# x turned and projection weights chunked in memory, and idle products during the routing, in a hybrid attention and mixture-of-experts block

## What was changed

x comes to the chip a second time, turned (x_cols): channels on the partitions, one row of 16 KB for each partition, loaded in four parts of 4 KB rows. w_in is stored by chunks of 128 columns, each chunk with 8 KB rows for each partition, w_kvb and w_out likewise. The transposes of x are gone; ACT and DVE split x from SBUF, in four steps in place of eight. The constants for the bias are loaded first and converted by DVE, and the bias products come first on TensorE, four groups ahead of the products for k_b and v_b and two groups in the middle of them. The other constants are loaded in one transfer behind two chunks of weights. During the routing TensorE makes five products of 128 x 512 and one of 128 x 256 whose results nobody reads.

```diff
@@ -96,8 +96,6 @@
 
     x_v = x[0].rearrange("(a p) d -> p a d", p=P)
     out_v = out[0].rearrange("(a p) d -> p a d", p=P)
-    w_in_v = w_in[0].rearrange("(k p) c -> p k c", p=P)
-    w_out_v = w_out[0].rearrange("(c p) d -> p c d", p=P)
 
     w_gate_v = w_gate[0].rearrange("(i v u) (p k) f -> i v p u (k f)", v=2, u=2, k=KD)
     w_up_v = w_up[0].rearrange("(i v u) (p k) f -> i v p u (k f)", v=2, u=2, k=KD)
@@ -157,7 +155,7 @@
         max_i = sb("max_i", [P, 1], i32)
 
 
-        x_raw = xt_arena[:, :].rearrange("p (a d) -> p a d", a=TA)
+        x_cols_f32 = xt_arena[:, :].rearrange("p (k t) -> p k t", t=T)
         x1T = ot_arena[:, :].rearrange("p (k t) -> p k t", t=T)
         y_slots = xt_arena[:, 0:2048]
         oT = ot_arena[:, :].rearrange("p (k t) -> p k t", t=T)
@@ -394,15 +391,12 @@
 
         @block.sync
         def _(sp):
-            sp.dma_start(cst[:, 0:P], consts[:, 0:P]).then_inc(ident_in, 16)
+            sp.dma_start(oh_f32, consts[:, C_KEPT:C_END]).then_inc(oh_in, 16)
             for q in range(4):
-                sp.dma_start(x_raw[:, :, 512 * q:512 * q + 512],
-                             x_v[:, :, 512 * q:512 * q + 512]).then_inc(x_in[q], 16)
-                if q == 0:
-                    sp.dma_start(oh_f32, consts[:, C_KEPT:C_END]).then_inc(oh_in, 16)
+                sp.dma_start(xt_arena[:, 1024 * q:1024 * q + 1024],
+                             x_cols[:, 1024 * q:1024 * q + 1024]).then_inc(x_in[q], 16)
             for h in range(2):
-                sp.dma_start(wkvb[:, 8 * h:8 * h + 8, :],
-                             w_in_v[:, 8 * h:8 * h + 8, KVB0:KVB0 + 2 * P]).then_inc(kvb_in[h], 16)
+                sp.dma_start(ot_arena[:, CHUNK * h:CHUNK * h + CHUNK], w_kvb[h]).then_inc(kvb_in[h], 16)
 
             PROJECTED = (qb_mm, ka_mm, qa_mm, vt_mm)
 
@@ -413,12 +407,13 @@
                     if reuse:
                         sp.wait_ge(PROJECTED[c], s - 1)
                     slot = 4 * u + c
-                    sp.dma_start(ring[:, slot, :].rearrange("p (k c) -> p k c", c=P),
-                                 w_in_v[:, :, col:col + P * PAIRS][:, :, ds(P * s, P)]).then_inc(chunk_in[slot], 16)
+                    src = w_in[col // P:col // P + PAIRS, :, :][ds(s, 1), :, :]
+                    sp.dma_start(ring[:, slot, :], src.rearrange("o p n -> p (o n)")).then_inc(chunk_in[slot], 16)
+                    if reuse is False and c == 1:
+                        sp.dma_start(cst[:, :], consts[:, 0:C_KEPT]).then_inc(consts_in, 16)
 
             pair_chunks(0, 0, False)
-            sp.dma_start(cst[:, P:C_KEPT], consts[:, P:C_KEPT]).then_inc(consts_in, 16)
-            pair_chunks(1, 1, False)
+            pair_chunks(1, 1, None)
             with sp.Fori(1, PAIRS // 2) as i:
                 for u in range(2):
                     pair_chunks(2 * i + u, u, True)
@@ -449,13 +444,11 @@
             early_duo(10)
             for n in range(16):
                 slot = n % 8
-                dc, g = divmod(n, 4)
                 if n < 8:
                     sp.wait_ge(PROJECTED[n % 4], 7 + n // 4)
                 else:
                     sp.wait_ge(mix_mm, n - 7)
-                sp.dma_start(ring[:, slot, :].rearrange("p (c d) -> p c d", c=4),
-                             w_out_v[:, 4 * g:4 * g + 4, 512 * dc:512 * dc + 512]).then_inc(chunk_in[slot], 16)
+                sp.dma_start(ring[:, slot, :], w_out[n]).then_inc(chunk_in[slot], 16)
                 if n == 7:
                     sp.wait_ge(qa_mm, PAIRS)
                     for q in range(4):
@@ -544,9 +537,6 @@
             for part, src in enumerate((rel_hi, rel_mid, rel_lo)):
                 rows = slice(part * BUCKETS, (part + 1) * BUCKETS)
                 pool.tensor_copy(rel_parts[rows, :], src[rows, :]).then_inc(rel_ready, 1)
-            pool.wait_ge(rel_ready, 3)
-            pool.wait_ge(oh_in, 16)
-            pool.tensor_copy(oh_bf[:, :], oh_f32[0:96, :]).then_inc(rel_ready, 1)
 
             pool.wait_ge(bias_ready, 4)
             pool.wait_ge(bias_act, 2)
@@ -595,9 +585,9 @@
 
             act.dma_start(rel3[0:96, :], rel_bias).then_inc(rel_in, 16)
 
-            for g in range(8):
-                act.wait_ge(xt_mm, g + 1)
-                copy(x_hi[:, 2 * g:2 * g + 2, :].rearrange("p k t -> p (k t)"), bank[g][:, :]).then_inc(x_hi_ready, 1)
+            for q in range(4):
+                act.wait_ge(x_in[q], 16)
+                copy(x_hi[:, 4 * q:4 * q + 4, :], x_cols_f32[:, 4 * q:4 * q + 4, :]).then_inc(x_hi_ready, 1)
 
             def kvb_high_parts(h):
                 act.wait_ge(kvb_in[h], 16)
@@ -609,14 +599,14 @@
                 copy(w_hi(c), ring[:, 4 * u + c, :]).then_inc(hi_ready[c], 1)
 
             kvb_high_parts(0)
+            kvb_high_parts(1)
+            act.dma_start(sinks_sb, sinks[0].partition_broadcast(P)).then_inc(small_in, 16)
+            act.dma_start(small[:, 16:32], gains).then_inc(small_in, 16)
+            high_parts(0, 0, 0)
             for b in (4, 5):
                 act.wait_ge(bias_mm, b + 1)
                 copy(bias_b[:, :, 32 * b:32 * b + 32],
                      bank[b][:, :].rearrange("p (j h) -> p h j", h=HEADS)).then_inc(bias_act, 1)
-            kvb_high_parts(1)
-            act.dma_start(sinks_sb, sinks[0].partition_broadcast(P)).then_inc(small_in, 16)
-            act.dma_start(small[:, 16:32], gains).then_inc(small_in, 16)
-            high_parts(0, 0, 0)
             act.dma_start(small[:, 164:228], ln1_cols).then_inc(small_in, 16)
             act.dma_start(router_bias[:, 0:GROUPS], b_rg[0].partition_broadcast(P)).then_inc(small_in, 16)
             act.dma_start(router_bias[:, GROUPS:36],
@@ -637,6 +627,7 @@
             act.wait_ge(small_in, 16 * 5)
             act.wait_ge(pool_setup, 2)
             act.wait_ge(consts_in, 16)
+            act.wait_ge(x_lo_ready, 4)
             copy(incl_r, incl).then_inc(sp_hi_ready, 1)
             copy(ones_r, ones).then_inc(sp_hi_ready, 1)
             for ahead in (oa_raw, ob_raw, va_ready):
@@ -813,16 +804,21 @@
                 dve.wait_ge(semaphore, steps[0])
 
 
-            for g in range(8):
-                dve.wait_ge(x_hi_ready, g + 1)
-                dve.tensor_tensor(x_lo[:, 2 * g:2 * g + 2, :].rearrange("p k t -> p (k t)"), bank[g][:, :],
-                                  x_hi[:, 2 * g:2 * g + 2, :].rearrange("p k t -> p (k t)"),
-                                  ALU.subtract).then_inc(x_lo_ready, 1)
-            for b in range(4):
+            dve.wait_ge(oh_in, 16)
+            dve.tensor_copy(oh_bf[:, :], oh_f32[0:96, :]).then_inc(rel_ready, 1)
+            for q in range(4):
+                dve.wait_ge(x_hi_ready, q + 1)
+                dve.tensor_tensor(x_lo[:, 4 * q:4 * q + 4, :], x_cols_f32[:, 4 * q:4 * q + 4, :],
+                                  x_hi[:, 4 * q:4 * q + 4, :], ALU.subtract).then_inc(x_lo_ready, 1)
+
+            def bias_columns(b):
                 dve.wait_ge(bias_mm, b + 1)
                 dve.tensor_copy(bias_b[:, :, 32 * b:32 * b + 32],
                                 bank[b][:, :].rearrange("p (j h) -> p h j", h=HEADS)).then_inc(bias_ready, 1)
+
             for h in range(2):
+                for b in (2 * h, 2 * h + 1):
+                    bias_columns(b)
                 dve.wait_ge(kvb_hi_ready, h + 1)
                 dve.tensor_tensor(kvb_lo[:, h, :, :], wkvb[:, 8 * h:8 * h + 8, :], kvb_hi[:, h, :, :],
                                   ALU.subtract).then_inc(kvb_lo_ready, 1)
@@ -1200,34 +1196,27 @@
         def _(pe):
             mm = pe.matmul
 
-            pe.wait_ge(ident_in, 16)
-            for g in range(8):
-                if g % 2 == 0:
-                    pe.wait_ge(x_in[g // 2], 16)
-                for kk in range(2):
-                    for a in range(TA):
-                        k = 2 * g + kk
-                        last = pe.transpose(bank[g][:, T * kk + P * a:T * kk + P * a + P],
-                                            x_raw[:, a, P * k:P * k + P], ident)
-                last.then_inc(xt_mm, 1)
-
-            pe.wait_ge(rel_ready, 4)
-            for b in range(6):
-                pe.wait_ge(x_lo_ready, b + 1)
+            def bias_products(b):
                 for jj in range(32):
                     j = 32 * b + jj
                     last = mm(bank[b][:, 16 * jj:16 * jj + 16], oh_bf[:, 191 - j:319 - j], rel_parts[:, :],
                               start=True, stop=True)
                 last.then_inc(bias_mm, 1)
 
-            pe.wait_ge(x_lo_ready, 8)
+            pe.wait_ge(rel_ready, 4)
+            for b in range(4):
+                bias_products(b)
             for h in range(2):
                 pe.wait_ge(kvb_hi_ready, h + 1)
+                pe.wait_ge(x_lo_ready, 2 * h + 2)
                 for k in range(8 * h, 8 * h + 8):
                     for which in range(2):
                         to, cols = bank[6 + which][:, 0:T], slice(P * which, P * which + P)
```

(22 more changed lines are left out.)

## What the kernel has to compute

```python
proj = einsum('bsd,dc->bsc', x, w_in)             # 2048 -> 4352 columns
q_a, k_a, v_a, q_b, k_b, v_b = split(proj)        # 16 heads of 64; k_b, v_b: 2 heads
o_a = stick_breaking_attention(q_a, k_a, v_a)
o_b = sliding_window_sink_attention(q_b, k_b, v_b, rel_bias, sinks)
mixed = concatenate([rmsnorm(o_a, g_a), rmsnorm(o_b, g_b)])
h = layernorm(2 ** 0.25 * x + mixed @ w_out)
# routing: top 1 of 4 groups, then top 2 of its 8 experts, by softmax
hid = silu(h @ w_gate[e]) * (h @ w_up[e]) * gates # 32 experts, 2048 -> 512
out = layernorm(2 ** 0.25 * h + sum_e hid @ w_down[e])
```

## Baseline

| what | value |
|---|---|
| device time, median of 3 (lowest, highest) | 1290.84 us (1290.28, 1293.91) |
| profiled execution: time, span | 1291.37 us, 1289.4 us |
| busy in the span: PE, PEld, DVE, ACT, POOL | 75%, 45%, 29%, 22%, 4% |
| bytes moved by the DMA queues, mean rate | 463.00 MB, 359 GB/s |
| chain that ended last, by engine | DMA 49%, PE 45%, SPq 2% |
| PE busy in 10 to 20, 20 to 30, 30 to 40 us | 7.16, 10.00, 10.00 us |
| PE busy in 100 to 200, 200 to 300, 300 to 400 us | 100.00, 97.59, 93.15 us |
| DMA in 300 to 320, 340 to 350, 350 to 360 us | 161, 199, 385 GB/s |
| DMA in 374 to 375, 380 to 390, 390 to 400 us | 0, 403, 423 GB/s |
| DMA in 400 to 420, 420 to 440, 500 to 600 us | 420, 420, 428 GB/s |
| granted clock in 364 to 365, 366 to 375, 376 to 384 us | 1.00, 0.50, 1.00 |

### One profiled run, no edit

The page is one execution under the profiler, slowest core; times in us unless marked ns, Lnnn a source line. Parts: engine busy times, 40 slices in busy tenths (PEclk is TensorE's granted clock), DMA queues, the critical chain, the costliest instruction groups (busy, mean ns, idle before and its releaser), DMA issues.

```text
span 1289.4 us, 15811 instructions
## 1 busy us (share of the span) xinstructions
PE 962.3 (75%) x6501; PEld 577.7 (45%) x6501; DVE 379.1 (29%) x670; ACT 288.3 (22%) x481; POOL 51.8 (4%) x60
## 2 busy tenths in 40 slices
PE   7999999999979676468449645865685396458575
PEld 6999999978844142124114311521341143114221
DVE  5667677686342130021003000300300030003005
ACT  4776676773131010001001000100100010001012
POOL 1012111110000000000000000000000000000002
PEclk8999999999989797688779777986886797779778
DMA  9965558486679999999999999999999999999995
GB/s 285 231 159 131 131 131 262 163 346 218 253 322 421 425 426 428 427 429 427 429 429 426 429 429 426 429 430 427 428 430 427 428 429 427 428 429 426 428 418 191
DMA packets 113688, 463.00 MB, mean 359 GB/s; under 512 B 5088, under 2 KB 72928, under 8 KB 85488
## 3 DMA queue, kind: packets, MB, share of 16 engines
q1 hardware_dynamic: 112800, 462.33, 90.1%
q10 hardware_dynamic: 848, 0.09, 0.1%
HBM read 460.31 MB, written 2.10 MB: 359 GB/s over the span
## 4 chain that ended last, share of the span: by engine, by line
DMA 49%; PE 45%; SPq 2%; DVE 1%; issue 1%; ACT 1%; ACTq 0%; POOL 0%; DVEq 0%
DMA ring<-in_w_exp_up 31%; DMA ring<-in_w_exp_down 17%; PE bank L1500 10%; PE bank L1245 5%; PE bank L1246 5%; PE bank L1247 5%; PE bank L1512 4%; PE bank L1275 2%; PE bank L1486 2%; PE bank L1277 2%; PE bank L1276 2%; SPq L438 2%; PE bank L1458 1%; PE bank L1317 1%; PE bank L1588 1%
## 5 line engine op out<-in xcount | busy, mean ns | idle before, releaser
L1500 PE MATMUL bank<-ring,ot_arena 128*32 128x512 f32 x1344 | 245.3, 721 | 159.3 <-DMA ring<-in_w_exp_up 111.8
L1500 PEld LDWEIGHTS bank<-ring,ot_arena 128*32 128x32 f32 x1344 | 65.5, 129 | 323.9 <-issue 282.1
L1512 PE MATMUL bank<-ring,xt_arena 128*32 128x512 f32 x576 | 108.7, 727 | 111.3 <-DMA ring<-in_w_exp_down 111.3
L1245 PE MATMUL bank<-hx_r,ring_r 128*128 128x256 f32 x512 | 148.5, 290 | 0.0
L1246 PE MATMUL bank<-ln_gb_r,ring_r 128*128 128x256 f32 x512 | 144.7, 283 | 0.0
L1247 PE MATMUL bank<-hx_r,ring_r 128*128 128x256 f32 x512 | 144.7, 283 | 0.0
L1458 PEld LDWEIGHTS bank<-kv_arena,hx 128*128 128x128 f32 x512 | 114.1, 311 | 18.2 <-issue 17.3
L1458 PE MATMUL bank<-kv_arena,hx 128*128 128x128 f32 x512 | 116.9, 385 | 1.2 <-DVE kv_arena L1057 1.2
L1500 PE MATMUL bank<-ln_gb,ot_arena 128*32 128x512 f32 x224 | 115.0, 673 | 0.0
L1500 PE MATMUL bank<-attention,ot_arena 128*32 128x512 f32 x224 | 115.0, 673 | 0.0
L1512 PEld LDWEIGHTS bank<-ring,xt_arena 128*32 128x32 f32 x576 | 28.1, 131 | 187.6 <-issue 138.4
(11 more groups left out here) (249 smaller groups left out, 1308.6 us busy)
## 6 DMA issues: line engine op xcount, KB each, us to landing
ring<-in_w_exp_up SPq DMA_DIRECT2D x60, 2048.0 KB, 21.8
ring<-in_w_exp_down SPq DMA_DIRECT2D x46, 2048.0 KB, 20.6
ring<-in_w_exp_gate SPq DMA_DIRECT2D x34, 2048.0 KB, 15.8
ring<-in_w_in SPq DMA_DIRECT2D x32, 1024.0 KB, 10.2
ln_gb<-in_w_exp_gate SPq DMA_DIRECT2D x15, 2048.0 KB, 18.8
attention<-in_w_exp_gate SPq DMA_DIRECT2D x15, 2048.0 KB, 23.2
ring<-in_w_out SPq DMA_DIRECT2D x16, 1024.0 KB, 5.1
ln_gb<-in_w_exp_down SPq DMA_DIRECT2D x8, 2048.0 KB, 19.3
```

Of the source, the lines that this page charges most:

```text
L1245: mm(to[:, 0:T], hi[:, k, :], x_hi[:, k, :], start=(k == 0), stop=False)
L1500: last = mm(to, xg[:, k, cols], w[u][:, DE * kk:DE * kk + DE], start=(k == 0), stop=(k == KD - 1))
L1512: last = mm(to, hid_t[:, 2 * n + jj, cols], w[u][:, at:at + 512], start=(n == 0 and jj == 0), stop=(n == 1 and jj == 1))
```

## Expected

The prediction took the end to be a fixed-length stretch of expert weight loads at 403 to 428 GB/s, waiting for TensorE's first quad. 1290.8 - 5.2 (start) - 0.1 (routing) gave about 1285.4 us, range 1282.5 to 1288.0 us.

## Measured

The edit hardly moved the run time (-0.34%).

| | before | with the change |
|---|---|---|
| device time, median of 20 (lowest, highest) | 1293.11 us (1290.28, 1295.37) | 1288.95 us (1287.63, 1290.27) |
| profiled execution: time, span | 1291.37 us, 1289.4 us | 1287.93 us, 1286.1 us |
| DMA queues: packets | 113688 | 43656 |
| busy PE, DVE, ACT in the span | 75%, 29%, 22% | 75%, 29%, 22% |

The ratio is 0.9966 with a 95% interval of 0.9960 to 0.9973: 4.4 us faster, 3.5 to 5.2 us by the interval, 4.2 us by the medians. The kernel before had a median of 1290.84 us in its first 3 executions and of 1293.11 us in 20; the profiled one, 1291.37 us, was faster than 18 of those 20, and that of the changed kernel, 1287.93 us, faster than 18 of its 20. The two profiled executions lie 3.3 us apart in span, about 1 us less than the result.

A forecast was written before the change was run, and what follows sets the result against it.

The forecast's parts named there:

- a microsecond saved before the first quad comes off the end: Ahead of the experts' first quad: each microsecond saved shortens the kernel one for one, as a weight-loading stretch of fixed length follows.
- the k and v products would begin near 13 us, 6.9 us earlier: Window attention's start: half the weights land at about 11 us, ScalarE copies for 1.9 us, then products begin; before, 19.9 us.
- the clock would cost as much at this place as before: First k and v products: TensorE waits before them in both kernels, so the clock starts at 0.50 again; no gain.
- the last third of the bias products: Bias products now standing between the k and v products: 1.7 us taken off the start's 6.9 us, leaving 5.2 us.
- the gap of 2.69 us: TensorE's wait for nothing shown, before the old k and v products: may return or hide, 2 us of doubt either way.
- the idle products fit and give 0.1 us: Routing, TensorE idle from 364.8 to 369.8 us: five products take 4.5 us, keep the clock up, first gather gains 0.1 us.
- the faster weights and the rest of the routing add nothing: After the start: later weights that land faster gain nothing, as TensorE is busy anyway; routing counted only for the gather's 0.1 us.

## Looking back

### Why the prediction was partly wrong

**Main cause of the measured outcome.** The products for k and v of the window attention start earlier, since TensorE no longer turns x and the bias products run while x still lands. They began at 15.12 us in place of 19.93 us and ended 2.30 us earlier, and everything behind them follows. With this new start and without the idle products the kernel took 1290.06 us against 1293.13 us (ratio 0.9975, 0.9966 to 0.9985); with the new start and the weights in their old short rows it took 1288.95 us, the time of the full change; with the long rows alone it took 1292.96 us and with the idle products alone 1292.94 us against 1293.13 us, no measurable gain. How much of it x turned in memory brings and how much the new order was not run apart. Between the profiled executions the 3.3 us come from: 2.30 us at the start, 0.39 us in the routing, 0.17 us from the first gather to the DMA-bound stage, and 0.4 us within that stage, whose length varies by 0.7 us over the eight profiles.

**That a microsecond saved before the first quad comes off the end.** This held. The DMA-bound stretch was 872.8 to 873.5 us long in eight profiles of eight kernels, wherever it began: the kernel before and two variants of it, with the idle products or the long rows added, which keep the old start, and five kernels with the new start, the changed one and four variants of it. With the first half of the k and v weights loaded ahead of the second half of x, the start became 3.39 us shorter, the stretch began 3.39 us earlier, and the kernel took 1285.20 us, 3.75 us less than the changed one.

**That the k and v products would begin near 13 us, 6.9 us earlier.** This is the step that failed. They began at 15.12 us, 4.8 us earlier. The prediction put the landing of the first half of the weights at about 11 us, by dividing the bytes ahead of it by a rate. The rate was right: the 3.31 MB of the constants, x and this half had moved by about 10.9 us, going back from 4.25 MB at 13.15 us at the 415 GB/s of that stretch. But the transfer was complete only at 13.13 us, when 0.94 MB of other transfers had landed too. Its completion comes in 16 parts: fifteen came between 11.00 and 11.87 us, the eighth at 11.36 us, and the last one 1.26 us after the fifteenth. So 1.26 us of the 2.1 us are one late part of sixteen. The last part came 0.7 to 1.9 us behind the eighth in all five kernels with the new start. The Trainium skill (page DMA: Bandwidth & Descriptors, section Queues, rings and completion order) has one copy split over up to 16 rings, each on a DMA engine of its own, and completion that is not first in, first out for the engine that issues. The trace agrees as far as it goes: the completion has 16 parts, and the queues moved 0.94 MB of other transfers before the last of them. Which DMA engine had the late part, and why it was late, stays open.

**That the clock would cost as much at this place as before.** The slow pace did come, and its size was wrong in the profiled pair: 26 products at 0.21 us in place of 18, and 6.52 us in place of 5.71 us for the first 32 products, so 0.8 us more. The slow pace lasted 3.5 to 5.8 us in seven of the eight profiles, with both ends of that range in kernels with the old start and near both in kernels with the new. The prediction took one draw of this for a constant. It also laid the slow pace to the wait ahead of the products. In the three kernels with the old start the clock is on record as falling to 0.50 at 16.95, 15.89 and 15.45 us, which is 0.1, 0.6 and 2.2 us before the bias products paused. The forecast was 6.9 us less 1.7 us for the last third of the bias products, 5.2 us; with 2.1 us less for the late landing and 0.8 us less for the slow pace it is 2.3 us, as measured.

**That the gap of 2.69 us might come again or hide.** It was not there in any kernel with the new start, also where TensorE had no pause between 5.5 us and 30.5 us because products were added in the wait. It stood, with 2.2 to 2.7 us, in all three kernels with the old start, and there the trace has a load of 16 KB of instructions at 17.11, 16.65 and 17.38 us, of 1.1 to 1.2 us, beside gaps that began at 17.04, 16.50 and 17.64 us. Each gap ended 1.4 us after that load. In the five kernels with the new start the first such load begins at 11.0 to 12.1 us, in four of them in TensorE's wait for the weights and in the fifth beside the added products. So the gap may have been a wait for instructions that now hides in the other wait. The nearness in time is all that speaks for it, and no run tested it.

**That the idle products fit and give 0.1 us.** They fit: 4.56 us for five (4.5 us forecast), ending 0.57 us before the ranks could begin. Their worth was mis-sized. Without them the first gather and the eight passes behind it took 10.9, 11.4 and 11.8 us in three profiles, in which the clock came back to 1.00 at 0.18, 1.21 and 2.05 us into the passes; with them they took 10.7 us every time. The prediction read the 10.9 us, of which 0.17 us could be gained at most, but that was the luckiest of the three. By medians, taking them out of the changed kernel cost 1.1 us; putting them alone into the kernel before gave 0.2 us with an interval from 1.7 us slower to 0.6 us faster. So the trace shows up to 1.1 us, and the times leave it between nothing and about 1 us.

**That the faster weights and the rest of the routing add nothing.** The faster weights were judged rightly: with the long rows alone the kernel took 1292.96 us against 1293.13 us, ratio 0.9999 (0.9990 to 1.0008). In the routing a wait of 0.41 us on VectorE between the ranks and the next operation, seen with the old start, is gone with the new one, with or without idle products. Nothing foresaw it and its cause is open.

**The sum and the range.** 5.4 us were forecast (the terms of 5.2 and 0.1 us add up to 5.3 us), and 4.2 us by medians (4.4 us by the ratio) were measured, 3.1 us of them also without the idle products. The direction was right. That the total came nearer than the start, with 2.3 us in place of 5.2 us, is luck: the gains in the routing and behind it, 1.0 us between the profiles, were put at 0.1 us. The time, 1288.95 us, lies 3.5 us above the forecast of 1285.4 us and 0.95 us above the range's upper end of 1288.0 us. Of the 3.5 us, 1.2 us are gain that did not come. The other 2.3 us are the base: the forecast was hung on a median of three executions, 1290.84 us, of a kernel that spreads from 1290.28 to 1295.37 us and has a median of 1293.11 us in 20. The same 5.4 us off that median would have been 1287.7 us. Both profiled executions are on the fast side, the one of before by 1.7 us and the other by 1.0 us, and so the profiles explain 3.3 us where the medians show 4.2 us.

### What to carry to other kernels

When a stage of fixed length ends the kernel, follow the chain back to what lets it begin, and price a change only by what it does to that chain: 5 us of transposes and waits at the very start were worth something 400 us later, and 70,000 fewer packets nothing that could be measured. A transfer's landing isn't the bytes ahead of it over the rate: its last part came 0.7 to 1.9 us after the eighth of sixteen. Read the order of issue, and put the first operand that TensorE needs ahead of all that can wait, which took another 3.4 to 3.75 us off here; then look what sets the start next (here it was the last quarter of x). Where TensorE starts after an idle spell, count a slow stretch of varying length, and take the time of before from enough executions to see how wide it spreads.

### What the runs showed of the hardware

- After a wait TensorE ran products of 128 x 256 every 0.21 us and then every 0.12 us, 3.5 to 5.8 us after the first. 128 bias products of 16 columns, back to back for 3.6 us, did not bring the fast pace: of the 38 products of 320 columns right behind them the first 24 came every 0.27 us and the others every 0.14 us. In the kernel with long rows alone the clock fell from 1.00 to 0.50 at 15.45 us in the midst of 190 such bias products without a pause. That products come at the slow pace after a wait is in line with the Trainium skill (page TensorE: Matmul & The Clock Gate, section What's actually happening), which has the slow clock as the default and activity as what releases it.
- A granted clock of 1.00 in the first microseconds can mean that nothing was recorded: in the five kernels with the new start the first record is one of 1.00 (2.4 GHz) that begins at 15.29 to 21.00 us, and ahead of it a window reads 1.00 while products have the pace that the kernel before had at 0.50 (1.2 GHz). The same page (section Seeing it yourself) warns that clock events in a trace have been unreliable. Here the recorded rises agree with the pace (20.70 us and 20.6 to 20.8 us in the changed kernel); what misled was the stretch without a record, and the spacing of equal products showed it.
- Rows of 512 B moved about 290 GB/s (17 to 21 us with the weights back in short rows) and rows of 8 KB 414 GB/s (21 to 34 us in the changed kernel), and yet the long rows moved neither the kernel before (ratio 0.9999) nor the changed one (0.9966 with, 0.9967 without).
- One transfer's completion comes in 16 parts that can lie far apart: those of the first half of the k and v weights came from 11.00 to 13.13 us in the changed kernel, fifteen of them by 11.87 us.
- After 190 products of 16 columns TensorE paused for 2.2 to 2.7 us beside a load of 16 KB of instructions; beside products of 320 columns, 0.27 us apart, such a load brought no pause.
- The kernels spread unequally: from 1290.28 to 1295.37 us before, 1287.63 to 1290.27 us with the change (20 executions each), 1287.36 to 1288.54 us with added products in the wait at the start as well (5). The varying slow stretches may be the cause, but that was not shown: with long rows alone, where they are as in the kernel before, 11 executions spread only from 1291.10 to 1294.08 us.
